# Two staging buffers and an earlier u-projection in the pooling branch of a hybrid decoder layer

## What was changed

The staging tile `us` becomes two, taken in turn by the groups, and a function `uproj` holds the u-projection with its copies. `uproj` of the first group is emitted ahead of the loop. In the loop, each group first emits `uproj` of the group that follows (after the last group, the first one of the next token tile) and then its own pooling. The weight ticks and `ob_step` move from the head of a group to its end, and the preparation of the conditioning row (`ob_init`) from the head of the stage to the end of the first group. `pmb` shrinks from eight chunks to two, which all groups share, and the gate's `thb` becomes two tiles.

```diff
-        us = at("us", [P, 2, 528], F32, RX + 32768)
+        usb = [at("usA", [P, 2, 528], F32, RX + 32768), at("usB", [P, 2, 528], F32, RX + 36992)]
-        pmb = at("pmb", [P, 8, TT], BF16, RX + 45568)
+        pmb = at("pmb", [P, 2, TT], BF16, RX + 49792)
-        thb = at("thb", [P, TT], F32, RX + 61952)
+        thbs = [at("thb0", [P, TT], F32, RX + 60032), at("thb1", [P, TT], F32, RX + 62080)]
...
-        S.dma("sp", lambda e: e.dma_start(out=srow2[:], in_=rows_d[:, 0, :]), "c_srow2", writes=["srow2", "S2a", "S2b"] + [f"xrb{i}" for i in range(4)])
-        silu_row(srow2, "srow2", wTb2[:, 0, :], "wTb2")
+        def ob_init():
+            S.dma("sp", lambda e: e.dma_start(out=srow2[:], in_=rows_d[:, 0, :]), "c_srow2", writes=["srow2", "S2a", "S2b"] + [f"xrb{i}" for i in range(4)])
+            silu_row(srow2, "srow2", wTb2[:, 0, :], "wTb2")
...
-        ob_step()
...
+        def uproj(mt_, blk_):
+            m0_ = mt_ * TT
+            ust = usb[blk_ % 2]
+            usk = f"us{blk_ % 2}"
+            for j in range(2):
+                c = 2 * blk_ + j
+                b = nb()
+
+                def mmu(e, c=c, b=b, m0_=m0_):
+                    ins = None
+                    for k in range(8):
+                        ins = e.matmul(ps[b][:, :], lhsT=slots[3][:, k, c * P:(c + 1) * P], rhs=hT_all[:, k, m0_:m0_ + TT], start=(k == 0), stop=(k == 7))
+                    return ins
+                S.op("pe", mmu, reads=["S3"] + [f"hT{mt_}_{k}" for k in range(8)], writes=[f"ps{b}"])
+                S.op("pool", lambda e, j=j, c=c: e.tensor_copy(out=ust[:, j, 0:16], in_=uh[:, c, :]), reads=["uh"], writes=[usk])
+                S.op("act", lambda e, j=j, b=b: e.activation(out=ust[:, j, 16:16 + TT], in_=ps[b][:, :], func=AF.Identity),
+                     reads=[f"ps{b}"], writes=[usk])
+                S.op("pool", lambda e, j=j, c=c: e.tensor_copy(out=uh[:, c, :], in_=ust[:, j, TT:TT + 16]), reads=[usk], writes=["uh"])
+
+        uproj(0, 0)
         for mt in range(4):
...
             for blk in range(4):
                 win = 2 ** (blk + 1)
-                tick(5)
-                if mt < 3:
-                    ob_step()
-                for j in range(2):
...
-                src, srck = us, "us"
+                us = usb[blk % 2]
+                usk = f"us{blk % 2}"
+                if blk < 3:
+                    uproj(mt, blk + 1)
+                elif mt < 3:
+                    uproj(mt + 1, 0)
+                src, srck = us, usk
...
+                tick(5)
+                if mt == 0 and blk == 0:
+                    ob_init()
+                if mt < 3:
+                    ob_step()
             flush()
...
+                thb = thbs[c % 2]
+                thk = f"thb{c % 2}"
```

More of the change, by code:

```diff
@@ L522, in build_nc @@
         mB = at("mB", [P, 8, NTOK], BF16, RX + 0)
-        us = at("us", [P, 2, 528], F32, RX + 32768)
-        sa = at("sa", [P, 2, 528], F32, RX + 36992)
-        sb_ = at("sb", [P, 2, 528], F32, RX + 41216)
-        tmp16 = at("tmp16", [P, 2, 16], F32, RX + 45440)
-        pmb = at("pmb", [P, 8, TT], BF16, RX + 45568)
-        poolB = at("poolB", [P, 8, TT], BF16, RX + 53760)
-        thb = at("thb", [P, TT], F32, RX + 61952)
+        usb = [at("usA", [P, 2, 528], F32, RX + 32768), at("usB", [P, 2, 528], F32, RX + 36992)]
+        sa = at("sa", [P, 2, 528], F32, RX + 41216)
+        sb_ = at("sb", [P, 2, 528], F32, RX + 45440)
+        tmp16 = at("tmp16", [P, 2, 16], F32, RX + 49664)
+        pmb = at("pmb", [P, 2, TT], BF16, RX + 49792)
+        poolB = at("poolB", [P, 8, TT], BF16, RX + 51840)
+        thbs = [at("thb0", [P, TT], F32, RX + 60032), at("thb1", [P, TT], F32, RX + 62080)]
         wTb2 = at("wTb2", [P, 2, D], F32, RW + 2 * 16384)
@@ L605, in build_nc @@
                     c = 2 * blk + j
-                    S.op("dve", lambda e, j=j, c=c, src=src, win=win: e.scalar_tensor_tensor(
-                        out=pmb[:, c, :], in0=src[:, j, 16:16 + TT], scalar=1.0 / win, in1=us[:, j, 16:16 + TT], op0=ALU.mult, op1=ALU.subtract),
-                        reads=[srck, "us"], writes=[f"pmb{c}"])
+                    S.op("dve", lambda e, j=j, src=src, win=win, us=us: e.scalar_tensor_tensor(
+                        out=pmb[:, j, :], in0=src[:, j, 16:16 + TT], scalar=1.0 / win, in1=us[:, j, 16:16 + TT], op0=ALU.mult, op1=ALU.subtract),
+                        reads=[srck, usk], writes=[f"pmb{j}"])
                     if mt == 0:
@@ L611, in build_nc @@
                              reads=[srck, "invc"], writes=["tmp16"])
-                        S.op("dve", lambda e, j=j, c=c: e.tensor_tensor(out=pmb[:, c, 0:16], in0=tmp16[:, j, :], in1=us[:, j, 16:32], op=ALU.subtract),
-                             reads=["tmp16", "us"], writes=[f"pmb{c}"])
+                        S.op("dve", lambda e, j=j, us=us: e.tensor_tensor(out=pmb[:, j, 0:16], in0=tmp16[:, j, :], in1=us[:, j, 16:32], op=ALU.subtract),
+                             reads=["tmp16", usk], writes=[f"pmb{j}"])
                 for j in range(2):
@@ L620, in mmp @@
                         for jj in range(2):
-                            ins = e.matmul(ps[b][:, :], lhsT=wpl[:, 2 * blk + jj, j * P:(j + 1) * P], rhs=pmb[:, 2 * blk + jj, :], start=(jj == 0), stop=(jj == 1))
+                            ins = e.matmul(ps[b][:, :], lhsT=wpl[:, 2 * blk + jj, j * P:(j + 1) * P], rhs=pmb[:, jj, :], start=(jj == 0), stop=(jj == 1))
                         return ins
-                    S.op("pe", mmp, reads=["S2c", f"pmb{2 * blk}", f"pmb{2 * blk + 1}"], writes=[f"ps{b}"])
+                    S.op("pe", mmp, reads=["S2c", "pmb0", "pmb1"], writes=[f"ps{b}"])
                     S.op("dve", lambda e, c=c, b=b: e.tensor_scalar(out=poolB[:, c, :], in0=ps[b][:, :], scalar1=V(V_BP, c), scalar2=V(V_PS, c),
@@ L644, in build_nc @@
                 S.op("pe", mmgb, reads=["S0"] + hkeys, writes=[f"ps{b}"])
-                S.op("act", lambda e, b=b: e.activation(out=thb[:], in_=ps[b][:, :], func=AF.Tanh, scale=0.5), reads=[f"ps{b}"], writes=["thb"])
+                thb = thbs[c % 2]
+                thk = f"thb{c % 2}"
+                S.op("act", lambda e, b=b, thb=thb: e.activation(out=thb[:], in_=ps[b][:, :], func=AF.Tanh, scale=0.5), reads=[f"ps{b}"], writes=[thk])
                 b2 = nb()
@@ L653, in build_nc @@
                 S.op("pe", mmB, reads=["S1"] + [f"poolB{k}" for k in range(8)], writes=[f"ps{b2}"])
-                S.op("dve", lambda e, c=c, b2=b2, m0=m0: e.scalar_tensor_tensor(out=mB[:, c, m0:m0 + TT], in0=thb[:], scalar=1.0, in1=ps[b2][:, :],
-                                                                              op0=ALU.add, op1=ALU.mult),
-                     reads=["thb", f"ps{b2}"], writes=[f"mB{mt}_{c}"])
+                S.op("dve", lambda e, c=c, b2=b2, m0=m0, thb=thb: e.scalar_tensor_tensor(out=mB[:, c, m0:m0 + TT], in0=thb[:], scalar=1.0, in1=ps[b2][:, :],
+                                                                                       op0=ALU.add, op1=ALU.mult),
+                     reads=[thk, f"ps{b2}"], writes=[f"mB{mt}_{c}"])
         flush()
```

## The program it belongs to

```python
# u_pool, g_b: parts of h @ w_in
for gi, win in enumerate((2, 4, 8, 16)):            # 4 groups of 256 channels
    seg = uf[..., gi * 256:(gi + 1) * 256]
    cs = jnp.cumsum(seg, axis=1)
    cs_prev = jnp.pad(cs, ((0, 0), (win, 0), (0, 0)))[:, :s]
    cnt = jnp.minimum(pos + 1.0, float(win))
    outs.append((cs - cs_prev) / cnt - seg)          # trailing mean minus value
p = jnp.concatenate(outs, axis=-1)
pooled = (block_diag(p, w_pool) + b_pool) * pool_scale
branch_b = pooled @ w_branch_b
merged = sigmoid(g_a) * branch_a + sigmoid(g_b) * branch_b
# also: mod = silu(c) @ w_ada + b_ada   (the modulation, here computed on VectorE)
```

## Where the time went without the edit

| what | us |
|---|---|
| time, median of 3 runs | 1766.86 (1765.96 to 1767.57) |
| the profiled execution's own time | 1768.52 |
| span of its slowest core (core 5) | 1767.0 |
| spans of the other cores | 1755.1 to 1766.2 |
| busy on core 5: TensorE / VectorE / ScalarE / GpSimd | 1168.8 / 810.7 / 793.9 / 361.3 |
| mean granted TensorE clock on core 5 | 0.840 |

### One profiled run, no edit

How to read it: one execution, slowest core, us unless ns; L and a number is a source line. 1 busy time by engine, 2 the same in 40 slices (tenths; PEclk the granted TensorE clock), 3 DMA queues, 4 the chain that set the end, 5 groups by cost and what they waited for, 6 DMA issues and landing times.

```text
span 1767.0 us, 17383 instructions; the slowest of 8 cores (1755.1 to 1767.0 us)
## 1 busy us (share of the span) xinstructions
PE 1168.8 (66%) x5152; PEld 519.9 (29%) x5152; DVE 810.7 (46%) x1122; ACT 793.9 (45%) x1140; POOL 361.3 (20%) x389
## 2 busy tenths in 40 slices
PE   0135435437567613576776779978799989899992
PEld 0012212213223201132232344434344434344441
DVE  4157678677677823656433242244322132141215
ACT  2358778778887783011111413125442523424243
POOL 0014455446465741100101023300000000000000
PEclk9667668669688855788888979988899999999996
DMA  8531220110200045142200433064110230320005
GB/s 254 166 96 36 73 62 21 48 48 1 72 1 1 1 154 171 67 142 72 72 1 0 140 98 119 1 224 157 72 36 1 80 112 1 107 84 1 1 1 190
DMA packets 37661, 131.85 MB, mean 75 GB/s; under 512 B 3136, under 2 KB 6464, under 8 KB 37568
## 3 DMA queue, kind: packets, MB, share of 16 engines
q1 hardware_dynamic: 37568, 130.74, 22.5%
HBM read 122.34 MB, written 8.39 MB: 74 GB/s over the span
## 4 chain that ended last, share of the span: by engine, by line
PE 44%; ACT 17%; DVE 14%; DMA 12%; issue 9%; POOL 1%; SPq 1%; DVEq 0%; ACTq 0%; POOLq 0%
PE ps L833 12%; PE ps L819 11%; DVE xr L396 5%; PE ps L587 3%; PE ps L706 3%; PE ps L715 3%; DMA gtb<-w_in 3%; PE ps L642 2%; PE ps L651 2%; PE ps L416 2%; DMA wTs<-w_adaT 2%; DMA xt<-xin 2%; ACT slot L240 2%; ACT xn L345 2%; DVE sa L600 2%
## 5 line engine op out<-in xcount | busy, mean ns | idle before, releaser
L396 DVE SCALAR_TENSOR_TENSOR xr<-xs,vecs,xr 128x512 f32<-128x512 f32 x192 | 200.9, 1046 | 120.5 <-ACT xr L392 102.0
L833 PE MATMUL ps<-slot,ff 128*128 128x512 bf16 x1024 | 228.6, 385 | 34.3 <-ACT ff L823 34.3
L837 DVE TENSOR_TENSOR x<-ps,x 128x512 f32<-128x512 f32 x128 | 88.5, 691 | 342.8 <-PE ps L833 342.8
L819 PE MATMUL ps<-h2T,slot 128*128 128x512 bf16 x1024 | 223.6, 379 | 1.3 <-DVE h2T L759 1.3
L822 ACT ACTIVATE rr<-ps 128x512 f32<-128x512 f32 x128 | 76.2, 595 | 265.0 <-PE ps L819 265.0
L833 PEld LDWEIGHTS ps<-slot,ff 128*128 128x128 bf16 x1024 | 100.2, 99 | 162.8 <-issue 48.4
L819 PEld LDWEIGHTS ps<-h2T,slot 128*128 128x128 bf16 x1024 | 100.2, 98 | 122.1 <-issue 1.5
L361 PE MATMUL ps<-ident,xn 128*128 128x128 bf16 x256 | 28.9, 302 | 155.8 <-ACT xn L351 148.5
L416 PE MATMUL ps<-xrb,wa_g 128*128 128x512 bf16 x128 | 51.4, 493 | 118.2 <-DVE hT_all L364 27.1
L446 POOL TENSOR_TENSOR t<-t,a 128x512 f32<-128x512 f32 x64 | 97.5, 1542 | 43.9 <-ACT a L439 19.3
L621 PE MATMUL ps<-pmb,wpl 128*128 128x512 bf16 x64 | 29.8, 620 | 115.4 <-DVE pmb L606 76.2
(11 more groups left out here) (132 smaller groups left out, 1914.0 us busy)
## 6 DMA issues: line engine op xcount, KB each, us to landing
xt<-xin SPq DMA_DIRECT2D x12, 2048.0 KB, 10.1
gtb<-w_in SPq DMA_DIRECT2D x40, 512.0 KB, 4.2
wTb<-w_adaT SPq DMA_DIRECT2D x16, 1024.0 KB, 5.0
stgE<-w_dn SPq DMA_DIRECT2D x24, 512.0 KB, 4.6
wTs<-w_adaT SPq DMA_DIRECT2D x4, 2048.0 KB, 27.6
gtb<-w_up SPq DMA_DIRECT2D x16, 512.0 KB, 3.6
yout<-x SPq DMA_DIRECT2D x16, 512.0 KB, 4.8
gtb<-w_b SPq DMA_DIRECT2D x8, 512.0 KB, 5.1
```

Of the source, the lines that this page charges most:

```text
L396: S.op("dve", lambda e, i=i, c=c, k=k: e.scalar_tensor_tensor(out=xr[:, i, :], in0=xs[:, i, k:k + TT], scalar=V(V_CW0 + k, c), in1=xr[:, i ...
L819: ins = e.matmul(ps[b][:, :], lhsT=slots[us_][:, k, j * P:(j + 1) * P], rhs=h2T[:, k, m0:m0 + TT], start=(k == 0), stop=(k == 7))
L833: ins = e.matmul(ps[b][:, :], lhsT=fb[:, j, s * P:(s + 1) * P], rhs=slots[ds_][:, j, half * 512:(half + 1) * 512], start=(j == 0), stop=(j ...
L837: S.op("dve", lambda e, s=s, half=half, b=b, mt=mt: e.tensor_tensor(out=x1[:, mt * 4 + s, half * 512:(half + 1) * 512], in0=ps[b][:, :], i ...
```

## Measured

Faster: a run takes 3.2% less time than it did.

The changed kernel takes 1712.94 us (median of 9 runs), the kernel before 1768.6 us (10 runs, with those that were made beside the changed kernel): a ratio of 0.9681, 95% interval 0.967 to 0.9692.

What follows compares the result with a forecast made beforehand. The prediction took VectorE as the pooling stage's bound once the next u-projection fills TensorE's wait. Gains of 19 + 23 + 8 = 50 us, less 2 us for slower matmuls, gave 1719 us, range 1703 to 1738 us.

Steps and rivals of the forecast that it cites:

- VectorE takes over as the bound: Pooling stage: with the next u-projection laid into TensorE's 115.4 us wait for pmb, VectorE sets the pace.
- The last tile: Last token tile, gate to gate: 30 us VectorE plus 28 us gate chunks; 77.9 to 58.6 us, gain 19 us.
- The second and third tile: Second and third token tile, gate to gate: 159.7 us to 136 us despite modulation reductions on VectorE, gain 23 us.
- The first tile: First token tile: conditioning row and weight casts move behind the first group, casts still delay later staging copies; gain 8 us.
- Two microseconds taken off for slower matmuls of a TensorE that still pauses: Whole sum: 2 us subtracted from the 50 us gain, for slower matmuls because TensorE still pauses.
- The way to a slower kernel: First tile loses 30 us to late casts on ScalarE, 17 reductions of 2.5 us hit VectorE; near 1775 us, chance 0.03.

## Looking back

### Why the prediction was right, and where it was off

The time was forecast at 1719 us, between 1703 and 1738 us, and faster; it came out at 1712.94 us. The gain was forecast at 48 us and measured at 55.7 us; most of the difference lies in the first token tile.

**Main cause.** The next group's u-projection now runs while VectorE makes the additions of this one. With all else of the change kept and this order undone the kernel took 1753.9 us, 0.9931 of the kernel before; with this order alone, the background steps left where they were, it took 1709.9 us, 0.9679, against 0.9681 for the whole change. TensorE's wait for the pooled tile `pmb` fell from 115.4 to 76.5 us, and the u-projection left the chain. By TensorE's time, the 58.2 us that the pooling stage got shorter are 38.9 us of this wait, 4.3 us of a wait ahead of the first u-projection, and 15.0 us of shorter matmuls (busy 191.9 us before, 176.9 us after, at a mean granted clock of 0.80 and 0.86). Two thirds of the wait stayed: what left the path is the u-projection, and TensorE now waits for VectorE. What the new order would give at an unchanged clock no run shows.

**VectorE takes over as the bound: right.** With 128 further matmuls in the u-projections TensorE was busy 25.9 us more in the pooling stage, and the kernel took about 5 us longer. With twelve additions fewer on VectorE, 16.2 us by the 1.35 us from one start to the next, it took 17.7 us less than with the new order alone; the pooling stage got 14.2 us shorter than in the changed kernel. The Trainium skill, "Perfetto Trace Analysis", section "Identifying Performance Opportunities", takes the engine of highest occupancy as the one to optimize first, and judges TensorE by its weight loads and not by its busy matmuls. Within the last tile's groups the trace agrees: VectorE is busy 23.42 us of 29.28 us, TensorE's weight loads 6.31 us (its matmuls 16.16 us), as this window of the changed kernel shows (us; busy of TensorE, its weight loads, VectorE, ScalarE, GpSimd; TensorE's granted clock; DMA share, GB/s):

```profile
893.20:922.48 29.28, 16.16 (x66) 6.31 (x64) 23.42 (x26) 4.53 (x7) 6.37 (x11) 0.80 0.06 18
```

**The last tile: right.** Thirty microseconds of VectorE were summed for its groups from ten additions, eight writes, eight evictions and four turnarounds; the trace has 29.28 us. The single terms were off by a little and both ways: dependent additions begin 1.35 us apart and not 1.26 us, and the four turnarounds (VectorE's waits for the pooling product) are 0.96 to 1.38 us and not 1.4 us. From the start of the third tile's gate chunks to the start of the last tile's, 58.6 us were forecast, a gain of 19 us; it is 57.94 us and 20.0 us.

**The second and third tile: the mechanism right, the closeness of the total partly luck.** Together 136 us were forecast, with five modulation reductions on VectorE's path (13 us) and the gate chunks overrun by some 4 us in each tile; with 58.6 us for each tile these terms add up to 138 us, and not 136 us. They took 136.53 us. In the trace four reductions stand ahead of a group's additions, 2.48 us each; the fifth falls into the gate chunks. The overruns are longer: the first additions begin 6.07 and 5.66 us after the u-projection behind the chunks, and 0.88 us after it in the last tile, which has no reductions. TensorE then waits 5.35 us and 4.94 us for the first pooled tile.

**The first tile: mis-sized, 8 us for 15.05 us.** The term that was off is ScalarE's wait for the weight casts ahead of the later staging copies: it was forecast to stay, and so to leave 8 us of gain; it stayed at half its old length. ScalarE's timeline before (start, duration, what; idle before, releaser):

```profile
683.80 1.06 ACT L240 ACTIVATE slot<-gtb 128x1024 bf16<-128x1024 f32 x1 [9.86 <-DMA gtb<-w_b]
685.09 1.06 ACT L240 ACTIVATE slot<-gtb 128x1024 bf16<-128x1024 f32 x1 [0.23 <-DMA gtb<-w_b]
689.02 1.06 ACT L240 ACTIVATE slot<-gtb 128x1024 bf16<-128x1024 f32 x1 [2.87 <-DMA gtb<-w_b]
692.77 1.06 ACT L240 ACTIVATE slot<-gtb 128x1024 bf16<-128x1024 f32 x1 [2.70 <-DMA gtb<-w_b]
693.74 0.58 ACT L591 ACTIVATE us<-ps 128x512 f32<-128x512 f32 x1
```

And in the changed kernel:

```profile
674.26 0.60 ACT L587 ACTIVATE usA<-ps 128x512 f32<-128x512 f32 x1 [7.03 <-PE ps L583]
...
679.59 0.60 ACT L587 ACTIVATE usB<-ps 128x512 f32<-128x512 f32 x1 [2.31 <-POOL usB L586]
...
681.48 2.20 ACT L240 ACTIVATE slot<-gtb 128x1024 bf16<-128x1024 f32 x2
687.34 1.06 ACT L240 ACTIVATE slot<-gtb 128x1024 bf16<-128x1024 f32 x1 [3.66 <-DMA gtb<-w_b]
688.82 1.06 ACT L240 ACTIVATE slot<-gtb 128x1024 bf16<-128x1024 f32 x1 [0.43 <-DMA gtb<-w_b]
693.46 1.06 ACT L298 ACTIVATE wTb<-srow 128x1024 f32<-128x1024 f32 x1 [3.58 <-DMA srow<-rows]
694.43 0.58 ACT L587 ACTIVATE usA<-ps 128x512 f32<-128x512 f32 x1
```

Before, the first staging copy came at 693.74 us, behind four casts that waited 15.7 us for their loads. In the changed kernel the first two groups are copied by then, two casts find their rows landed and wait for nothing, two more and the conditioning row wait 7.7 us together, and at 694.43 us ScalarE copies the third group. This wait is still on the path, but through VectorE: the preparation of the conditioning row now stands ahead of the second group's additions, whose input was ready. VectorE's and TensorE's timeline in the changed kernel:

```profile
694.69 1.22 DVE L299 SCALAR_TENSOR_TENSOR wTb<-wTb,srow 128x1024 f32<-128x1024 f32 x1 [11.55 <-ACT wTb L298]
...
701.62 1.87 PE L630 MATMUL ps<-pmb,wpl 128*128 128x512 bf16 x4 [16.23 <-DVE pmb L621]
```

Counted from the first matmul of the stage, the first pooling product comes 17.0 us earlier than before, the second only 9.7 us; the third and the fourth group add to that again. Either half of the change brings most of the gain: with the background steps moved and no earlier projection the first tile took 61.85 us, with the earlier projection alone 61.47 us, with both 58.97 us, from 74.02 us before. The two gains overlap, and the forecast had a size for neither.

**Two microseconds taken off for slower matmuls of a TensorE that still pauses: of the wrong sign.** The u-projection's matmuls got shorter, 419 ns in place of 472 ns in the mean. The granted clock over the stage was 0.86 (0.80 before), and in the last tile's groups 0.80 (0.78 before), means between the levels of 1.2 GHz (0.5) and 2.4 GHz (1.0).

**The way to a slower kernel**, late casts that hold up the first tile by 30 us and 17 reductions that land on VectorE's path in full, did not come about: the first tile got 15 us shorter with the 16.23 us wait in it, the trace has 16 reductions, and the second and third tile hold theirs and are still 23 us shorter. The reductions do cost: of the run with the order alone, the third tile, without any in its groups, took 59.10 us, that of the changed kernel 65.58 us.

### What to carry to other kernels

Where one engine's product feeds another's chain and comes back, look at which instruction stands next in each queue: emitting the next producer ahead of this group's consumer, with a second buffer, takes the shorter of the two off the path, here about 56 us for 4 KB a partition. Work the bound out anew from the engine that is left, with its start-to-start times, turnarounds and the background work in its queue. Changes that are made along the way are to be measured apart: the moved background steps, with the added buffers, gave 12 us by themselves and nothing on top of the new order.

### What the runs showed of the hardware that was not expected

A VectorE addition of 128x1054 float32 shows 1.25 us of busy time and dependent ones begin 1.35 us apart, so twelve of them weigh 16.2 us and not 15.1 us. For the busy time, the Trainium skill, "VectorE: DVE Perf Modes", in the section on the TRN2 errata, gives (N+151)/0.96 ns for such an addition, an estimate of 1255 ns at N = 1054; the trace agrees, with 1249 to 1256 ns in the mean of its groups.

More matmuls made others faster. With 8 more matmuls in each group's u-projection, TensorE paused less, and the granted clock in the last tile's groups rose from 0.80 to 0.87, as the window of that run shows (one profiled execution of each; columns as in the window above):

```profile
895.50:925.54 30.04, 20.33 (x90) 8.56 (x88) 23.11 (x26) 4.53 (x7) 3.99 (x11) 0.87 0.06 17
```

TensorE is busy 4.2 us more for 24 further matmuls, 174 ns each, which is less than the 216 ns that a matmul of the gate chunks takes at the full clock (1.73 us for eight): the pooling products, 439 ns in the mean in place of 499 ns, gave time back. The Trainium skill, "Perfetto Trace Analysis", section "Matmul Optimizations", says that the engine scales its power with its utilization, so that matmuls should run back to back; the trace agrees in this stretch, 0.87 against 0.80.
